# Four gated linears of a transformer in two passes over the tokens, with the first part's gate beside the second pass

### What is the reference?

```python
x = x + gt_m * rmsnorm(y, g_post_mix[l])          # y = mixer(...) @ w_out
h = modulate(x, g_pre_ffn[l], sh_f, sc_f)         # rmsnorm(x, g) * (1 + scale) + shift
x = x + gt_f * rmsnorm(swiglu(h, w_ffn_in[l], w_ffn_out[l]), g_post_ffn[l])
```

### What was edited?

Each of the four linears becomes two stages: `first`, a Linear over the first tokens (512 of 768 in layer 0, 256 of 512 in layer 1), and `SecondPart`, the same linear over the rest, which reads the same weights again. SecondPart takes over the work of the Gate stage, which falls away with the barrier ahead of it. From its fourth tile on, VectorE and ScalarE make one chunk of the first part's gate after each tile, and TensorE sums the squares of these. The second part's gate comes behind the last tile. The next linear's first two tiles take first all chunks of the first part (p = 0), then those of the second. In layer 1 both parts of a tile lie in one bank of PSUM. The rows of modulation weights that ride beside the mixer's linear of layer 0 come one to a tile, over 8 tiles, instead of two to a tile. The scratch of the gate moves to other addresses.

```diff
+    def halved(w, hi, lo, n, end, mode, groups, *gate, rows=None, twice=False):
+        first = Linear(k, w, hi, lo, [(0, n)], mode, k.y, rows=rows)
+        return SecondPart(k, w, hi, lo, first, end, mode, k.y, groups, *gate, twice=twice)
...
-    Linear(k, d["we_out"], k.h_hi, k.h_lo, X_CTX, "copy", k.y, rows=rows(32, 8, 2, (0, 1), [(0, "scale_ffn", (0, 1))]))
-    g = Gate(k, X_CTX, k.gate_mix[:, 0], k.scale_ffn[:, 0], k.shift_ffn[:, 0], k.h_hi, k.h_lo)
+    g = halved(d["we_out"], k.h_hi, k.h_lo, SEQ, TOK, "copy", X_CTX, k.gate_mix[:, 0], k.scale_ffn[:, 0], k.shift_ffn[:, 0], k.h_hi, k.h_lo,
+               rows=rows(32, 8, 1, (0, 1), [(0, "scale_ffn", (0, 1))]))
...
-    Linear(k, d["wo_out"], k.h_hi, k.h_lo, X_ONLY, "copy", k.y)
-    g = Gate(k, X_ONLY, k.gate_mix[:, 1], k.scale_ffn[:, 1], k.shift_ffn[:, 1, 0:1], k.h_hi, k.h_lo)
+    g = halved(d["wo_out"], k.h_hi, k.h_lo, SEQ // 2, SEQ, "copy", X_ONLY, k.gate_mix[:, 1], k.scale_ffn[:, 1], k.shift_ffn[:, 1, 0:1], k.h_hi, k.h_lo)
...
+class SecondPart(Linear):
+    LAG = 3
...
+    def side(self, pe, m):
+        if m == 1:
+            self.pe_sums(pe, 0)
+        if self.LAG + 1 <= m < self.M:
+            self.pe_squares(pe, 0, m - self.LAG - 1)
...
+    def scalar(self, act, chain):
...
+        def root(p):
+            act.wait_ge(*self.count("y_mean", p + 1))
+            inverse_root(act, chain, k, self.factor(p), self.factor(p)).then_inc(S["y_rstd"], 1)
...
+        def chunk(p, c):
+            act.wait_ge(*self.count("gate_x", p * DC + c + 1))
+            self.pre.part_hi(act, p, c)
+            square(p, c)
...
+        for m in range(self.M):
+            t0, t1 = self.parts[1]
+            act.wait_ge(S["tile_out"], self.b_out + m + 1)
+            act.activation(k.f_sq[:, m % 2, t0:t1].unsqueeze(1), self.tile(m), ACT.Square, scale=D ** -0.5).then_inc(S["sq_ready"], 1)
+            if m + 2 < self.M:
+                self.high(act, m + 2, (m + 2) // 2, m % 2)
+            else:
+                e = m + 2 - self.M
+                self.next.high(act, e, 0, e)
+            if m == self.LAG - 1:
+                root(0)
+            if m >= self.LAG:
+                chunk(0, m - self.LAG)
+        chunk(0, DC - self.LAG)
+        root(1)
+        act.preload_act_table_set("natural_log")
+        for c in range(DC - self.LAG + 1, DC):
+            chunk(0, c)
+        self.pre.act_shift(act, chain)
+        for c in range(DC - 1):
+            chunk(1, c)
+        log(0)
+        act.wait_ge(*self.count("gate_x", 2 * DC))
+        square(1, DC - 1)
+        self.pre.part_hi(act, 1, DC - 1)
+        log(1)
+        act.activation(k.n_r[:, 0:t1], k.n_r[:, 0:t1], ACT.Exp, scale=-0.5).then_inc(S["r_ready"], 1)
+        self.next.high(act, 2, 0, 2)
+
+    def vector(self, dve, chain):
...
+        def chunk(p, c):
+            (j, (a, b)), at = self.pre.of(p), p * DC + c
+            if c == 0:
+                dve.wait_ge(*self.count("y_rstd", p + 1))
+            dve.scalar_tensor_tensor(k.n_t[:, c % 2, a:b], k.y[:, c, a:b], self.gate_cols[:, j, c:c + 1], self.factor(p), ALU.mult, ALU.mult).then_inc(S["gate_t"], 1)
+            if p == 1 and c == 1:
+                self.pre.dve_shift(dve)
+            if at >= 1:
+                self.pre.part_lo(dve, (at - 1) // DC, (at - 1) % DC)
+            dve.wait_ge(*self.count("gate_t", at + 1))
+            dve.tensor_tensor(k.x[:, c, a:b], k.x[:, c, a:b], k.n_t[:, c % 2, a:b], ALU.add).then_inc(S["gate_x"], 1)
...
@@ the next linear's first two tiles
+        if isinstance(a, SecondPart):
+            order = []
+            for p in range(2):
+                for c in range(K):
+                    at = p * DC + c
+                    order += [hi_in(at), (0, 0, c, p), (0, 2, c, p), (1, 0, c, p), (1, 2, c, p)]
+                    if p == 1:
+                        order.append(lambda c=c: a.pe_squares(pe, 1, c))
+                    order += [lo_in(at), (0, 1, c, p), (1, 1, c, p)]
+                    if p == 0 and c == 1:
+                        order.append(lambda: a.pe_sums(pe, 1))
+                    if p == 0 and c >= DC - a.LAG - 1:
+                        order.append(lambda c=c: a.pe_squares(pe, 0, c))
```

More of the change, by code:

```diff
@@ L731, in body @@
             def body(m, i, e):
-                if not (isinstance(self.prev, Gate) and isinstance(m, int) and m == 2):
+                if not (isinstance(self.prev, (Gate, SecondPart)) and isinstance(m, int) and m == 2):
                     self.high(act, m, i, e)
@@ L755, in silu @@
             act.sem_inc(k.sems["silu_ready"], 1)
-        if not isinstance(self.prev, Gate):
+        if not isinstance(self.prev, (Gate, SecondPart)):
             self.high(act, 2, 0, 2)
@@ L798, in gpsimd, with two @@
             self.to.next.first_low(pool)
-    def two(self, pe, order):
-        k, left, begun, low = self.kit, [sum(1 for x in order if isinstance(x, tuple) and x[0] == e) for e in range(2)], set(), set()
-        for step in order:
+    def two(self, pe, order, groups=None):
+        k, begun, low = self.kit, set(), set()
+        one_bank = groups is not None and len(self.groups) == 1
+        groups = groups or self.groups
+        steps = [x if not isinstance(x, tuple) or len(x) == 4 else [x + (g,) for g in range(len(groups))] for x in order]
+        steps = [y for x in steps for y in (x if isinstance(x, list) else [x])]
+        left = {}
+        for x in steps:
+            if isinstance(x, tuple):
+                for key in (x[0], (x[0], x[3])):
+                    left[key] = left.get(key, 0) + 1
+        for step in steps:
             if not isinstance(step, tuple):
@@ L806, in two @@
                 continue
-            e, part, c = step
-            s = self.slot(e)
+            e, part, c, g = step
+            s, (t0, t1) = self.slot(e), groups[g]
             if e not in begun:
@@ L811, in two @@
                 pe.wait_ge(k.sems[f"psum_free{s}"], self.turn(0, e) + 2)
+                begun.add(e)
             if part == 2 and e not in low:
@@ L814, in two @@
                 low.add(e)
-            left[e] -= 1
+            for key in (e, (e, g)):
+                left[key] -= 1
             w, h = ((k.w_hi, self.hi), (k.w_hi, self.lo), (k.w_lo, self.hi))[part]
-            for g, (t0, t1) in enumerate(self.groups):
-                ins = pe.matmul(k.ps[:, self.step * s + g, 0:t1 - t0], w[:, s, c * P:(c + 1) * P], h[:, c, t0:t1], start=(e not in begun), stop=(left[e] == 0))
-            begun.add(e)
+            out = k.ps[:, self.step * s, t0:t1] if one_bank else k.ps[:, self.step * s + g, 0:t1 - t0]
+            ins = pe.matmul(out, w[:, s, c * P:(c + 1) * P], h[:, c, t0:t1], start=((e, g) not in begun), stop=(left[e, g] == 0))
+            begun.add((e, g))
             if left[e] == 0:
@@ L825, in tensor @@
         self.products(pe)
-        if self.to:
+        if self.to and not isinstance(self.to, SecondPart):
             pe.wait_ge(k.sems["sq_used"], self.b_sum + self.M - 1)
@@ L874, in products @@
         lo_in = lambda c: (lambda: pe.wait_ge(k.sems["pre_lo"], self.norm.b["pre_lo"] + c + 1))
+        if isinstance(a, SecondPart):
[11 more added lines that the diff above has]
+                        order.append(lambda c=c: a.pe_squares(pe, 0, c))
+            self.two(pe, order, self.groups if len(self.groups) == 2 else [(0, SEQ // 2), (SEQ // 2, SEQ)])
+            self.slabs(pe, tile, 2)
+            return
         if isinstance(a, (Modulation, Gate)):
@@ L972, in vector, with __init__, of, part_hi @@
             self.rows.finish(dve, chain)
+class HalfPre(Pre):
+    def __init__(self, kit, cols, shift, groups, hi, lo, parts, twice=False):
+        self.kit, self.cols, self.shift, self.groups, self.hi, self.lo, self.twice = kit, cols, shift, groups, hi, lo, twice
+        self.T, self.parts = groups[-1][1], parts
+        self.shift_at = (SEQ, TOK + 2) if twice else (self.T,)
+        self.b = {n: kit.reserve(n, c) for n, c in (("pre_hi", 2 * DC), ("pre_lo", 2 * DC), ("r_ready", 1))}
+    def of(self, p):
+        return (p if len(self.groups) == 2 else 0), self.parts[p]
+    def part_hi(self, act, p, c):
+        k, (j, (t0, t1)) = self.kit, self.of(p)
+        act.activation(self.hi[:, c:c + 1, self.columns(t0, t1)], k.x[:, c:c + 1, t0:t1], ACT.Identity, bias=0.0, scale=self.cols[:, j, c:c + 1]).then_inc(k.sems["pre_hi"], 1)
+    def part_lo(self, dve, p, c):
+        k, (j, (t0, t1)) = self.kit, self.of(p)
+        dve.wait_ge(k.sems["pre_hi"], self.b["pre_hi"] + p * DC + c + 1)
+        cols = self.columns(t0, t1)
+        dve.scalar_tensor_tensor(self.lo[:, c:c + 1, cols], k.x[:, c:c + 1, t0:t1], self.cols[:, j, c:c + 1], self.hi[:, c:c + 1, cols].bitcast(F32),
+                                 ALU.mult, ALU.subtract).then_inc(k.sems["pre_lo"], 1)
+    def dve_shift(self, dve):
+        if self.shift is not None:
+            dve.wait_ge(self.kit.sems["pre_hi"], self.b["pre_hi"] + DC + 1)
+        super().dve_shift(dve)
```

(117 more changed lines are left out.)

### What does the profiler show before the change?

How to read it: one execution, slowest core, us unless ns; L and a number is a source line. 1 busy time by engine, 2 the same in 40 slices (tenths; PEclk the granted TensorE clock), 3 DMA queues, 4 the chain that set the end, 5 groups by cost and what they waited for, 6 DMA issues and landing times.

```text
span 3210.4 us, 47822 instructions
## 1 busy us (share of the span) xinstructions
PE 3023.5 (94%) x16972; PEld 2443.7 (76%) x16972; DVE 1622.0 (51%) x2705; ACT 1035.6 (32%) x1842; POOL 1096.3 (34%) x634
## 2 busy tenths in 40 slices
PE   6998899999989899899998998999999999999997
PEld 4766688888878666789885765788887867688886
DVE  3466677753336564434246766442343367642423
ACT  4153411111223454422224334422223236532222
POOL 1262132323223212344443420344445311244443
PEclk8999999999999899999999998999999999999999
DMA  7202134433111001222221210323224100122222
GB/s 263 101 21 79 48 123 150 157 121 122 57 61 53 14 1 66 67 95 91 94 86 62 73 40 4 102 95 98 92 91 118 53 27 2 39 93 98 92 97 79
DMA packets 73196, 258.89 MB, mean 81 GB/s; under 512 B 9328, under 2 KB 11888, under 8 KB 70512
## 3 DMA queue, kind: packets, MB, share of 16 engines
q1 hardware_dynamic: 60256, 205.61, 19.6%
q10 hardware_dynamic: 12816, 51.65, 4.7%
HBM read 253.03 MB, written 2.10 MB: 79 GB/s over the span
## 4 chain that ended last, share of the span: by engine, by line
PE 84%; DVE 5%; issue 4%; ACT 2%; POOL 1%; ACTq 1%; PEld 1%; DMA 1%; POOLq 1%; SPq 0%; DVEq 0%; PEldq 0%
PE ps L852 59%; PE ps L818 7%; PE ps L2719 2%; PE ps L2733 2%; DVE ps L398 1%; PE ps L2888 1%; PE ps L2193 1%; PE ps L435 1%; PE ps L1123 1%; PE ps L1999 1%; PE ps L2950 1%; PE ps L2004 1%; ACT w_hi L638 1%; PEld ps L852 1%; POOL w_lo L776 1%
## 5 line engine op out<-in xcount | busy, mean ns | idle before, releaser
L776 POOL TENSOR_TENSOR w_lo<-w_raw,w_hi 128x1024 fp32r<-128x1024 f32 (+1 forms) x373 | 920.9, 2471 | 1751.0 <-ACT w_hi L638 1612.4
L638 ACT ACTIVATE w_hi<-w_raw 128x1024 fp32r<-128x1024 f32 (+1 forms) x373 | 386.3, 1038 | 1193.6 <-PE ps L852 985.1
L852 PE MATMUL ps<-h_hi,w_hi 128*128 128x258 f32 (+2 forms) x1824 | 327.3, 322 | 28.6 <-ACT w_hi L638 15.4
L852 PEld LDWEIGHTS ps<-h_hi,w_hi 128*128 128x128 f32 x1824 | 268.8, 191 | 64.8 <-ACT w_hi L638 17.4
L852 PE MATMUL ps<-h_lo,w_hi 128*128 128x258 f32 (+2 forms) x1824 | 316.9, 316 | 0.0
L852 PE MATMUL ps<-h_hi,w_lo 128*128 128x258 f32 (+2 forms) x1824 | 315.9, 315 | 0.0
L852 PEld LDWEIGHTS ps<-h_lo,w_hi 128*128 128x128 f32 x1824 | 268.2, 190 | 23.4
L852 PEld LDWEIGHTS ps<-h_hi,w_lo 128*128 128x128 f32 x1824 | 267.1, 190 | 23.7
L940 DVE CAST act_hi<-f_t 128x512 f32 (+1 forms) x88 | 167.5, 1903 | 12.5
L852 PE MATMUL ps<-hb_hi,w_hi 128*128 128x512 f32 x672 | 166.8, 390 | 1.7 <-issue 1.7
L852 PE MATMUL ps<-act_hi,w_hi 128*128 128x512 f32 (+1 forms) x660 | 153.1, 372 | 14.8 <-ACT w_hi L638 14.2
(11 more groups left out here) (357 smaller groups left out, 4941.7 us busy)
## 6 DMA issues: line engine op xcount, KB each, us to landing
w_raw<-in_ffn_in SPq DMA_DIRECT2D x176, 512.0 KB, 3.4
mod_row<-in_w_mod_rows ACTq DMA_DIRECT2D x64, 512.0 KB, 4.3
w_raw<-in_ffn_out SPq DMA_DIRECT2D x64, 512.0 KB, 3.4
w_raw<-in_ev_in SPq DMA_DIRECT2D x26, 512.0 KB, 3.5
w_raw<-in_ffn_out SPq DMA_DIRECT2D x32, 384.0 KB, 3.0
w_raw<-in_od_in SPq DMA_DIRECT2D x21, 512.0 KB, 3.4
mod_ring<-in_w_mod SPq DMA_DIRECT2D x8, 1024.0 KB, 14.1
wide_ring<-in_w_mod_wide ACTq DMA_DIRECT2D x8, 1024.0 KB, 4.8
```

The lines of the kernel that those rows point to most:

```text
L638: act.activation(k.w_hi[:, s, 0:self.KT * P], k.w_raw[:, s, 0:self.KT * P], ACT.Copy).then_inc(k.sems["w_hi_ready"], 1)
L776: ins = pool.tensor_tensor(k.w_lo[:, s, 0:self.KT * P], k.w_raw[:, s, 0:self.KT * P], k.w_hi[:, s, 0:self.KT * P].bitcast(F32), ALU.subtract)
L852: ins = pe.matmul(k.ps[:, self.step * s + g, 0:t1 - t0], w[:, s, c * P:(c + 1) * P], h[:, c, t0:t1], start=(n == 0), stop=(n == len(parts) ...
```

### How fast was the old version?

| | |
|---|---|
| time, median of 3 runs | 3213.43 us (3213.26 to 3214.43) |
| profiled execution | 3212.24 us |
| its span | 3210.4 us |
| TensorE busy | 3023.5 us (94%) |
| VectorE / ScalarE / GpSimd busy | 51% / 32% / 34% |
| mean granted clock of TensorE | 0.97 |
| time that the chain of waits puts on TensorE | 84% |

### What was expected?

TensorE's waits at the gates were to shrink, while passes over 256 tokens would be bound by weights: 70 us off four tails, 44 more in linears, about 6 for table loads and handovers, net 20 less: 3194 us, 3172 to 3216.

### Did it help?

Change in run time: +1.5%.

The changed kernel takes 3261.34 us, median of 4 runs (3258.93 to 3263.6), against 3213.77 us before in the same comparison: ratio 1.0147, 95% interval 1.0133 to 1.016. That is 47.6 us more where 20 us less was forecast, and outside the range. The profiled execution's span is 3260.6 us, against 3210.4.

What follows compares the result with a forecast made beforehand.

Steps and rivals of the forecast that it cites:

- the tail: Last tile to next linear's third tile: 52.7 to 33 us in layer 0, 39.1 to 24 in layer 1; 70 less altogether.
- the linears lose 50: Four linears: 44 us more from loading and splitting slabs twice, plus about 6 for two table loads and seam handovers.
- The second miss: Layer 0's mixer linear: from 69 us to 75, as 8 x (5.54 + 3.8).
- passes over 256 tokens would be bound by their supply: Halved linears: slab supply 3.5 us a tile against TensorE's 3.0; layer 0 FFN 50 to 59, layer 1 44 to 58, 33 to 48.
- The way to a slower kernel that the prediction named: Second pass: gate steps hold back weight copies, tile 5 us not 3.8; 30 to 40 more, about 3228; slower 0.14.

### Why was the prediction wrong?

The kernel became slower because the four linears grew by 67.7 us in all, from their first matmul to their last, while the tails behind them, up to the next linear's third tile, gave back 14.4. The main cause of the growth: each slab of weights is now loaded, copied and subtracted twice, and this supply holds TensorE up in two ways. In layer 1's passes over 256 tokens the supply sets the tile itself: 3.42 us of load, 1.06 of copy and 2.40 of subtraction follow each other, over two slots 3.6 us a tile, where TensorE needs 2.84. And in layer 0's mixer linear, in its pass over 512 tokens, GpSimd's subtractions draw out VectorE's sums over rows of modulation weights, so that VectorE needs 7.8 us a tile. With the supply of the four linears cut to one chunk of 128 columns a slab, but for the first two slabs of each first pass, and every matmul, eviction and gate step kept, the kernel took 3212.97 us instead of 3261.34: as much as before the change.

**The step that failed was the tail.** The prediction let the tails win 70 us and the linears lose 50; the traces have 14 and 68. So 56 of the 68 us between forecast and measured lie in the tail. The prediction took the time from the linear's last tile to the next linear's third tile as 52.7 and 39.1 us, and foresaw 33 and 24. The traces have 44.3 and 33.5 us before, 39.0 and 33.0 after. Three things were wrong in it.

1. The start of the tail was misread. In the chain of waits TensorE's last row before the gate ended at 346.2 us, and I took that for the end of the linear. The chain had only gone over to the engines that ended last (eviction, copy, the next slab's subtraction, the barrier). TensorE did a whole further tile in the meantime, up to 354.6 us; in layer 1 it worked until 1284.3 and not 1278.75. That is 8.4 and 5.5 us of work counted as tail at each gate.
2. The tail was taken for waiting. TensorE was busy for 32.0 of its 44.3 us in layer 0 and for 22.4 of 33.5 in layer 1. At the four gates it was idle ahead of the next linear's first matmul for 7.5, 7.5, 6.9 and 6.8 us, 29 in all, beside the barrier ahead of the third tile (4.2 to 4.8 us each), which the change keeps. No overlap could have won the 70 us that were foreseen.
3. The halved gate was priced like the whole. The next linear's dense matmuls still begin 7.0 us after the last tile (10.3 before), because their own slabs are split behind it. In layer 1 the second part's chunks of 256 tokens take 1.39 us each, where one of 512 took 2.28 before. So there the part from the start of the next linear's dense matmuls to the end of its first two tiles grew from 20.4 to 22.5 us. Another 4.9 us lie between its very first matmul, which now comes 1.2 us after the last tile, and the dense ones: TensorE waits there for the split of the two slabs. With the first part's gate moved behind the second pass, but for one chunk, the tails took 173.8 us against 156.9 before the change: by that run halving costs 17 us, and the overlap wins 31 back there.

**The second miss was layer 0's mixer linear**, forecast 6 us longer and 25.5 longer in fact. In its pass over 512 tokens VectorE needs 7.8 us from one eviction to the next, for an eviction, a sum of squares and two row sums, and a tile's matmuls are only 5.5 us. Seven of the 16 row sums took 3.1 to 3.4 us instead of 1.23 because they met GpSimd's subtraction. Without the row sums the linear took 80.3 us instead of 97.7, and the kernel 3246.94; its pass over 512 tokens took 47.3 us instead of 59.4, and 47.5 with the row sums kept and the supply cut. Before the change the row sums came four to a tile, in four tiles of the eight. VectorE then needed 10.4 us from one eviction to the next, more than the 8.4 of a tile's matmuls, and caught up in the tiles without row sums that followed; TensorE stood still for only 2.2 us in the whole linear. Spread over every tile of a shorter pass the row sums left no such room.

**That passes over 256 tokens would be bound by their supply was right in layer 1, and only in part elsewhere.** Forecast were 9, 14 and 15 us more for layer 0's FFN linear and layer 1's two; the traces show 10.9, 16.5 and 14.8. The sizes are right partly by luck. With the supply cut, layer 1's two linears gave back 8.5 us each, about half, and layer 0's FFN linear 3.0 of its 10.9.

**The way to a slower kernel that the prediction named** was that the gate's steps beside the second pass would hold back the weights' copies, up to 5 us a tile. They do hold them back, but the supply weighs more. A tile of the second pass took 4.8 us in layer 0's mixer linear, and 4.4 with the steps moved behind the pass. With the steps moved behind the pass the four linears took 13.4 us less, 11.0 of it in layer 0, 7.0 in its FFN linear, where it is the larger share of the loss. With them kept and the supply cut the linears took 41 us less. So they are not the main cause.

**What stays open**: with the supply cut the four linears still take 26.8 us more than before (236.4 against 209.6); the kernel is as fast as before only because the tails are 21 us shorter. The 26.8 us are 4.7, 7.9, 8.1 and 6.3 in the order of the linears. One part is TensorE's clock. In layer 1's mixer linear the first two tiles take 14.0 us at a mean granted clock of 0.52, with and without the supply cut, though each tile's matmuls at full clock are 2.84 us. Before the change the first two tiles, of 512 tokens, took 15.1 us at 0.78. Over that linear the mean clock was 0.93 before and 0.88 with the supply cut, which makes an estimated 3.4 us of its 8.1 (0.12 of 56.5 us lost against 0.07 of 48.4). Why it stays low for longer is not shown. Another part can be the gate's steps, in layer 0's FFN linear above all. No run parts these from the greater number of short tiles and the eviction's way to the next copy. Nor is the supply's latency in the passes over 256 tokens parted from its hold on VectorE.

### What carries over to other kernels?

Before work is cut into more passes, set the time of the shorter tile's matmuls beside what each tile needs whatever its length: load, conversion, eviction and work that rides along. In layer 1 the tile went from 5.5 to 2.8 us of matmuls over a supply of 3.6, and in layer 0 from 8.4 to 5.5 and 2.8 over row sums that needed 7.8. And read the gain of an overlap from the waiting engine's own idle time in the stretch: a chain of waits tells what ended last, and the last row that it has of an engine is not where that engine stopped.

### What did the runs show of the hardware?

A short VectorE instruction can take as long as the GpSimd instruction that it meets. The sum of squares over 256 tokens (0.43 us with the supply cut) took 2.42 here, beside a subtraction that had begun 0.26 us earlier:

```profile
1283.42 2.39 POOL L776 TENSOR_TENSOR w_lo<-w_raw,w_hi 128x1024 fp32r<-128x1024 f32 x1 [2.25 <-ACT w_hi L638]
...
1283.68 2.42 DVE L691 TENSOR_TENSOR n_acc<-n_acc,f_sq 128x256 f32<-128x256 f32 x1 [0.62 <-ACT f_sq L589]
```

Both read two tiles in SBUF. The eviction, which reads PSUM (for a "copy" linear), took 0.42 or 0.43 us with and without the supply cut. The delay goes the other way too: beside layer 0's mixer linear a row sum began at 341.45 us and took its usual 1.23 us, and a subtraction that began 0.26 us after it took 3.18 us instead of 2.40. More slabs to subtract mean more such meetings: of the 16 row sums beside that linear four were drawn out before the change (3.24 to 3.26 us) and seven after.
